# Heads of a gated linear attention: small fp32 steps regrouped between the large products on TensorE

## The chip, the cores and the metric

One core of one Trainium2 chip runs the whole program. The metric is the device time of one execution in microseconds (us). A profiled execution gives the trace; the engines are TensorE (PE; PEld is its weight load), VectorE (DVE), ScalarE (ACT), GpSimd (POOL) and SyncE (SP, which issues DMAs).

## What is computed

One layer of a decoder with two branches, for 1024 prompt tokens and 64 sample tokens (8 sequences of 8). A normalised input `xn` is multiplied by one wide weight matrix. Its columns are split into a recurrent branch, the q, k, v and gate columns of a gated linear attention with 4 heads (key width 128, value width 256), a low-rank forget gate, and two merge gates. The change lies in the heads. Of the reference:

```python
g = jax.nn.log_sigmoid((a_lo @ w_a2 + b_a)) / GATE_NORM      # per key dimension
b = jnp.cumsum(gc, axis=2)                                     # within a chunk
diff = b[:, :, :, None, :] - b[:, :, None, :, :]
decay = jnp.exp(jnp.where(causal[:, :, None], diff, -jnp.inf))
att = jnp.einsum('bhtd,bhsd,bhtsd->bhts', qc, kc, decay)
o = (jnp.einsum('bhts,bhsv->bhtv', att, vc) + jnp.einsum('bhtd,bhdv->bhtv', qc * jnp.exp(b), S))
S_new = (jnp.exp(b_last[:, :, 0, :])[..., None] * S + jnp.einsum('bhsd,bhsv->bhdv', kc * jnp.exp(b_last - b), vc))
o = o * lax.rsqrt(jnp.mean(o * o, axis=-1, keepdims=True) + EPS)
y_b = jnp.einsum('btv,vd->btd', o * gla_norm_g * jax.nn.silu(z_gla), w_gla_o)
```

## The kernel before

Tokens lie along the free axis, 1088 of them (padded to 1092) in three pieces of 364. A large product is a **job**: one 128-column block of the input weights against all tokens, 8 contraction blocks by 3 pieces. Numbers are fp32, split into a high and a low half, so each contraction block takes three matmuls (`split_product`, L825 to L827: high by high, high by low, low by high). One piece of a job is a **part**, 24 matmuls. A job needs its weights split: ScalarE copies the high half (`hi`, L1358), GpSimd subtracts to get the low half (`lo`, L756), and semaphore `lo_ok` lets TensorE begin (`start_job`). `hi` for a later job waits until the job that used the same buffer is done.

A head runs jobs 1 to 6 (k, two value halves, two gate halves, and the q of the next head); `part(c, bank, j)` is piece j of job c, in PSUM banks 0 to 2 (`bankA`) or 3 to 5 (`bankB`) by turns. Between the parts stand **small steps** that work on banks 6 and 7:

- `g0` to `g2`: the forget gate; `dg0`, `dg1`: the diagonals of the chunks' attention.
- `L0` to `L6` (`level`, L1047): attention between the two halves of blocks of 128, 64, 32, ... tokens, each with operands scaled for that level. L0 takes 16 matmuls of 64 columns, the others 32 matmuls of 32 columns.
- `vt0`, `vt1` (`transposes`, L1075) turn the two value halves, `kT` the scaled keys, each in three groups a, b, c (4, 4 and 1 token tiles); `att` (`turn`) turns the odd chunks of the attention matrix.
- `smp`, `Oa`, `Os`, `sKV`: the same for the sample tokens; `KV` (`outer`, L1082): the state's updates; `O00` to `O11` (`output`, L1090 and L1092): the outputs; `nrm`: the mean squares.

`head_steps` lists them in the order in which TensorE issues them, with the engine that drains each ("act" is ScalarE, "dve" is VectorE). Step n uses bank 6 + n mod 2, so `c_step` makes TensorE wait until step n-2 is drained (`drained_at(h, INDEX[name] - 2)`). TensorE's order is written out by hand in the loop over `HEADS`; the small steps that stand next to each other there form one **block** between large matmuls.

VectorE runs, for the levels (`dve_head`): operands of level l (`level_operands`, L2225 and two of L2227; they need ScalarE's exponentials of that level and, from l = 2 on, that TensorE is done with level l-2), then the distances of level l+2 (`distance`, L2211), then the masked copy of level l-1 out of PSUM into `att` (`keep_level`, two of L2246), which drains it. TensorE's `level(l)` waits for the operands by `lev_qk`. Then come the scaled keys (`kt`), the sample's copies, the first gate product into `keep` (L2301), the state's updates (L2309 to L2316), the sample's keys (L2320 to L2330), and the second gate product (L2348). ScalarE's order (`act_head`) interleaves the exponentials (`level_exp`), the copies of finished jobs (`vT`, L1644, L1656), `hi`, and the drains of the transposes (`token_tiles`, L1602).

Of the kernel before, what the change touches and what calls it, by code (L numbers as in the profile page):

```python
# [33 lines left out]
ALU = mybir.AluOpType  # L34
# [4 lines left out]
KT = D // P  # L39
# [92 lines left out]
def head_steps():  # L132


    steps = [("g0", "act"), ("g1", "act"), ("g2", "act"), ("dg0", "dve"), ("dg1", "dve")]
    steps += [("L0", "dve"), ("L1", "dve"), ("L2", "dve"), ("vt0a", "act"), ("vt0b", "act"), ("vt0c", "act")]
    steps += [("L3", "dve"), ("L4", "dve"), ("L5", "dve"), ("L6", "dve")]
    steps += [("vt1a", "act"), ("vt1b", "act"), ("vt1c", "act"), ("smp", "dve")]
    steps += [("kTa", "act"), ("kTb", "act"), ("kTc", "act"), ("att0", "act"), ("att1", "act")]
    steps += [(f"KV{n}", "dve") for n in range(NCHUNK // 2)]  # L140
    steps += [("O00", "act"), ("O01", "act"), ("Oa", "act"), ("O10", "act"), ("O11", "act"), ("Os0", "act"), ("Os1", "act")]
    steps += [(f"nrm{j}", "act") for j in range(PIECES)]
    steps += [(f"sKV{n}", "dve") for n in range(NSEQ // 2)]
    return steps


def build(nc, t, out):
    ctx = ExitStack()
    with ctx:
# [19 lines left out]
        a = [o_const]  # L169
# [283 lines left out]
        def emptied(h, name):  # L453
            return drained_at(h, INDEX[name])
# [367 lines left out]
        def _(pe):  # L822
# [193 lines left out]
            for h in range(HEADS):  # L1016
# [20 lines left out]
                def level(l):  # L1037
                    pe.wait_ge(s["lev_qk"], h * len(LEVELS) + (l + 1))

                    wide = max(LEVELS[l], WIN)  # L1040
                    swap = LEVELS[l] >= WIN

                    def emit(b):
                        for i in range(PAIRS):
                            for g in range(P // wide):
                                o = (g ^ 1 if swap else g) * wide
                                ins = pe.matmul(ps[g * wide:(g + 1) * wide, b, i * P + o:i * P + o + wide],  # L1047
                                                qk[:, l % 2, 2 * i * P + g * wide:2 * i * P + (g + 1) * wide],
                                                qk[:, l % 2, (2 * i + 1) * P + o:(2 * i + 1) * P + o + wide], start=True, stop=True)
                        return ins  # L1050
                    c_step(f"L{l}", emit)
# [13 lines left out]
                def transposes(prefix, src, groups):  # L1065

                    for name in groups:
                        g = "abc".index(name)

                        def emit(b):  # L1070
                            if g == 2:
                                pe.sem_inc(s["passed"], 1)
                            for n in range(4 * g, min(4 * g + 4, TTILES)):
                                nr = P if n < NCHUNK else STOK
                                ins = pe.transpose(ps[0:nr, b, (n % 4) * P:(n % 4 + 1) * P], src[:, n * P:n * P + nr], ident[:, :])  # L1075
                            return ins
                        c_step(prefix + name, emit)

                def outer(n):
                    def emit(b):  # L1080
                        for c in range(2):
                            ins = pe.matmul(ps[:, b, c * DV:(c + 1) * DV], kT[:, 2 * n + c, :], vv[:, 2 * n + c, :], start=True, stop=True)  # L1082
                        return ins
                    c_step(f"KV{n}", emit)
# [13 lines left out]
                def part(c, b, j, ks=range(KT)):  # L1098
                    ins = piece(N_GLA + c, b, xn, j, ks)
                    if j == PIECES - 1 and ks[-1] == KT - 1:  # L1100
                        ins.then_inc(s["job_done"], 1)
# [33 lines left out]
                def start_job(c):  # L1135
                    pe.wait_ge(s["lo_ok"], 6 * h + (N_GLA + c + 1))
# [17 lines left out]
                diagonal(0)  # L1154
                diagonal(1)
                part(2, bankA, 1)
                level(0)
                part(2, bankA, 2)
                level(1)
                start_job(3)  # L1160
                part(3, bankB, 0)
                level(2)
                pe.wait_ge(s["vT_ok"], 2 * h + 1)
                transposes("vt0", vT, "a")
                part(3, bankB, 1, EARLY)
                transposes("vt0", vT, "bc")
                part(3, bankB, 1, LATE)
                level(3)
                part(3, bankB, 2)
                level(4)  # L1170

                start_job(4)
                part(4, bankA, 0)
                level(5)
                part(4, bankA, 1)
                level(6)
                pe.wait_ge(s["vT_ok"], 2 * h + 2)
                transposes("vt1", vT, "a")
                part(4, bankA, 2, EARLY)
                transposes("vt1", vT, "bc")  # L1180
                part(4, bankA, 2, LATE)
                c_step("smp", sample_levels)
                pe.wait_ge(s["kt_ok"], h + 1)
                transposes("kT", kt, "a")
                start_job(5)
                part(5, bankB, 0)
                transposes("kT", kt, "bc")
                pe.wait_ge(*emptied(h, "L6"))
                part(5, bankB, 1, range(0, 2))
                turn(0)  # L1190
                part(5, bankB, 1, range(2, 4))
                turn(1)
                pe.wait_ge(*emptied(h, "kTc"))
                outer(0)
                outer(1)
                part(5, bankB, 1, LATE)
                outer(2)
                outer(3)
                part(5, bankB, 2)
                pe.wait_ge(s["qb_ok"], h + 1)  # L1200
                for g in range(2):

# [6 lines left out]
                        c_step("Oa", sample_state)  # L1209
                pe.wait_ge(s["sel_ok"], 1)  # L1210
                pe.wait_ge(*emptied(h, "Oa"))
                start_job(6)
                pe.wait_ge(s["zg_silu"], 2 * h + (ONE + 1))
                part(6, bankA, 0, range(0, 1))
                sample_output(0)
                part(6, bankA, 0, range(1, 2))
                sample_output(1)
                part(6, bankA, 0, range(2, KT))
                part(6, bankA, 1, range(0, 3))
# [132 lines left out]
        def _(act):  # L1352
# [236 lines left out]
            def act_head(h, last):  # L1589
# [59 lines left out]
                key = lambda c, n, nr: kT[0:nr, c:c + n, :]  # L1649
                token_tiles("vt0", value0, "a")  # L1650
                level_exp(4)
                token_tiles("vt0", value0, "bc")
                level_exp(5)
                level_exp(6)
                job_at(3)
                act.activation(p3(vT[:, :]), slot3(bankB), ACT.Copy).then_inc(s["vT_ok"], 1)  # L1656
                hi(3 * h, N_GLA + 5)
# [236 lines left out]
        def _(dve):  # L1894
# [306 lines left out]
            def dve_head(h, last):  # L2201
# [103 lines left out]
                for n in range(NCHUNK // 2):  # L2305
# [4 lines left out]
                    else:  # L2310
# [5 lines left out]
                    dve.scalar_tensor_tensor(st[:, 2 * n + 1, :], st[:, 2 * n, :], dlast[:, 2 * n + 1:2 * n + 2], ps[:, b, DV:2 * DV],  # L2316
                                             ALU.mult, ALU.add).then_inc(s["c_dve"], 1)

                dve.wait_ge(s["smp_hi"], h + 1)
                dve.memset(skey[3 * SGRP:P, :, :].bitcast(F32), 0.0)  # L2320
                dve.memset(sval[3 * SGRP:P, :, :].bitcast(F32), 0.0)
# [22 lines left out]
                    dve.wait_ge(s["sq_hi"], 2 * h + (m + 1))  # L2344
                    dve.tensor_tensor(sqs[:, 0, cols], qk[:, 0, cols], sqs[:, 1, cols].bitcast(F32), ALU.subtract).then_inc(s["sq_lo"], 1)

                dve.wait_ge(s["zg_tanh"], 2 * h + 2)
                dve.scalar_tensor_tensor(p3(keep[:, 2 * h + 1, :]), p3(vT[:, :]), 1.0, slot3(bankB), ALU.add, ALU.mult).then_inc(s["zg_silu"], 1)  # L2348
                add_squares(0)
                add_squares(1)  # L2350
                squares_lo(0)
# [349 lines left out]
```

## Time and profile before

| | us |
|---|---|
| three runs | 1087.67, 1086.47, 1087.39 |
| their median | 1087.39 |
| the profiled execution | 1086.59 |
| its span, first to last instruction | 1084.9 |
| TensorE busy in the span | 1070.7 (99%) |
| VectorE busy | 730.0 (67%) |
| ScalarE busy | 497.0 (46%) |
| GpSimd busy | 231.0 (21%) |

The four heads run one after another from about 412 to 800 us. In the rows below, times count from the first instruction of the span. Matmuls overlap: their starts, not their durations, give the pace.

### The profile page before, as it was taken

The numbers are of one execution on the slowest core, as the hardware profiler recorded it, in microseconds if no ns is written. First come the engines' busy times: TensorE is split into PE (matmuls) and PEld (weight loads), VectorE is DVE, ScalarE is ACT, GpSimd is POOL, SyncE is SP. The second block draws the span as 40 slices with busy tenths as digits, with TensorE's granted clock in tenths as the row PEclk, the third lists the DMA queues.
The fourth block names the chain that finished last, engine by engine and source line by source line (L and its number), as shares of the span: only waits on it lengthen the run. The fifth ranks groups of instructions, "written<-read, shape, count | busy, mean of one in ns | idle before, by whom it ended". The sixth has DMA issues, their size and how long they took to land.

```text
span 1084.9 us, 19489 instructions
## 1 busy us (share of the span) xinstructions
PE 1070.7 (99%) x7825; PEld 1031.0 (95%) x7825; DVE 730.0 (67%) x961; ACT 497.0 (46%) x693; POOL 231.0 (21%) x151
## 2 busy tenths in 40 slices
PE   8999999999999999999999999999999999999997
PEld 8999999999999999999999999999999999999886
DVE  6777888989644434854864694476479657666885
ACT  6455555567433325346545644554464233112533
POOL 5531222211111122111220121021021222121121
PEclk9999999999999999999999999999999999999999
DMA  7212222225233322202300321131014246345321
GB/s 230 57 39 64 64 64 64 64 60 166 81 99 101 101 80 69 75 20 64 100 21 21 93 70 40 53 91 40 21 63 163 78 156 228 120 139 175 120 95 77
DMA packets 101870, 95.62 MB, mean 88 GB/s; under 512 B 4504, under 2 KB 89368, under 8 KB 101800
## 3 DMA queue, kind: packets, MB, share of 16 engines
q1 hardware_dynamic: 92904, 85.70, 25.4%
q10 hardware_dynamic: 8896, 8.91, 2.5%
q8 instruction: 53, 0.87, 0.3%
q14 instruction: 17, 0.14, 0.0%
HBM read 73.01 MB, written 21.60 MB: 87 GB/s over the span
## 4 chain that ended last, share of the span: by engine, by line
PE 55%; issue 36%; POOL 4%; DVE 3%; DMA 1%; ACT 0%; POOLq 0%; SPq 0%; DVEq 0%; ACTq 0%
PE ps L825 11%; PE ps L826 11%; PE ps L827 11%; PE ps L1002 5%; PE ps L1003 5%; PE ps L1004 5%; POOL wlo L756 4%; PE ps L1321 2%; PE ps L1322 2%; PE ps L1323 2%; DVE act_h L2405 1%; PE ps L947 1%; DMA ngb<-in_norm_g 1%; DMA raw<-in_w_lru_o 0%; PE ps L852 0%
## 5 line engine op out<-in xcount | busy, mean ns | idle before, releaser
L825 PE MATMUL ps<-xn,whi 128*128 128x364 f32 (+1 forms) x1056 | 355.2, 336 | 1.1 <-DVE xn L1909 1.1
L827 PE MATMUL ps<-xn,wlo 128*128 128x364 f32 (+1 forms) x1056 | 346.2, 328 | 0.0
L826 PE MATMUL ps<-xn,whi 128*128 128x364 f32 (+1 forms) x1056 | 346.0, 328 | 0.0
L756 POOL TENSOR_TENSOR wlo<-raw,whi 128x1024 fp32r<-128x1024 f32 x54 | 150.0, 2778 | 577.0 <-ACT whi L1358 576.9
L825 PEld LDWEIGHTS ps<-xn,whi 128*128 128x128 f32 x1056 | 198.6, 188 | 4.5 <-issue 1.4
L826 PEld LDWEIGHTS ps<-xn,whi 128*128 128x128 f32 x1056 | 198.7, 188 | 0.2
L827 PEld LDWEIGHTS ps<-xn,wlo 128*128 128x128 f32 x1056 | 198.4, 188 | 0.0
L1358 ACT ACTIVATE whi<-raw 128x1024 fp32r<-128x1024 f32 x52 | 54.7, 1051 | 58.9 <-DMA raw<-in_w_lru_o 42.6
L799 POOL TENSOR_TENSOR wlo<-raw,whi 128x512 fp32r<-128x512 f32 x27 | 37.2, 1381 | 171.0 <-ACT whi L1512 171.0
L825 PE MATMUL ps<-act_h,whi 128*128 128x364 f32 (+1 forms) x192 | 63.0, 328 | 0.8 <-DVE act_h L2405 0.8
L826 PE MATMUL ps<-act_h,whi 128*128 128x364 f32 (+1 forms) x192 | 63.0, 328 | 0.0
L827 PE MATMUL ps<-act_h,wlo 128*128 128x364 f32 (+1 forms) x192 | 62.9, 328 | 0.0
L1002 PE MATMUL ps<-tf,whi 128*128 128x272 f32 x192 | 55.4, 288 | 0.1
L1003 PE MATMUL ps<-tf,whi 128*128 128x272 f32 x192 | 55.5, 289 | 0.0
L1004 PE MATMUL ps<-tf,wlo 128*128 128x272 f32 x192 | 55.3, 288 | 0.0
L1977 DVE SCALAR_TENSOR_TENSOR xc<-xbuf,vec,xc 128x1024 f32<-128x1024 f32 (+1 forms) x48 | 49.3, 1090 | 0.0
L1512 ACT ACTIVATE whi<-ps 128x512 fp32r<-128x512 f32 x36 | 21.4, 598 | 59.5 <-PE ps L1004 32.3
L1002 PE MATMUL ps<-xn,whi 128*128 128x272 f32 x144 | 41.5, 288 | 0.0
L1003 PE MATMUL ps<-xn,whi 128*128 128x272 f32 x144 | 41.5, 288 | 0.0
L1004 PE MATMUL ps<-xn,wlo 128*128 128x272 f32 x144 | 41.4, 288 | 0.0
L1512 ACT ACTIVATE whi<-raw 128x512 fp32r<-128x512 f32 x27 | 17.0, 631 | 49.1 <-PE ps L1004 36.7
L2246 DVE COPY_PREDICATED att<-lmask,ps 128x256 f32<-128x256 uint16 x56 | 26.0, 531 | 19.9 <-PE ps L1047 19.3
(371 smaller groups left out, 2335.2 us busy)
## 6 DMA issues: line engine op xcount, KB each, us to landing
raw<-in_w_in SPq DMA_DIRECT2D x56, 512.0 KB, 4.0
branch_a_in<-keep SPq DMA_DIRECT2D x8, 546.0 KB, 3.5
hzs<-branch_a_in SPq DMA_DIRECT2D x8, 546.0 KB, 5.7
mal<-gate_a SPq DMA_DIRECT2D x8, 544.0 KB, 3.7
xt<-in_x_prompt SPq DMA_DIRECT2D x8, 512.0 KB, 7.2
st<-in_state_gla ACTq DMA_DIRECT2D x4, 1024.0 KB, 5.5
out<-st ACTq DMA_DIRECT2D x4, 1024.0 KB, 4.6
raw<-in_w_gla_o SPq DMA_DIRECT2D x8, 512.0 KB, 4.7
```

The lines of the kernel that those rows point to most:

```text
L756: pool.tensor_tensor(wlo[:, c % 2], raw[:, c % 2], whi[:, c % 2].bitcast(F32), ALU.subtract).then_inc(s["lo_ok"], 1)
L799: pool.tensor_tensor(wlo[form_slot(f)], weights_of(f), whi[form_slot(f)].bitcast(F32), ALU.subtract).then_inc(s["fa_lo"], 1)
L825: pe.matmul(dst, wh, mh, start=first, stop=False)
L826: pe.matmul(dst, wh, ml, start=False, stop=False)
L827: return pe.matmul(dst, wl, mh, start=False, stop=last)
L1002: pe.matmul(dst, wh, mh, start=first and k == 0, stop=False, skip_group_check=True)
L1003: pe.matmul(dst, wh, ml, start=False, stop=False, skip_group_check=True)
L1004: ins = pe.matmul(dst, wl, mh, start=False, stop=(k == KH - 1), skip_group_check=True)
L1358: act.activation(whi[:, c % 2], raw[:, c % 2], ACT.Copy).then_inc(s["hi_ok"], 1)
L1512: act.activation(whi[form_slot(f)], weights_of(f), ACT.Copy).then_inc(s["f_hi"], 1)
L1977: ins = dve.scalar_tensor_tensor(dst, src, wk, dst, ALU.mult, ALU.add)
L2246: ins = dve.copy_predicated(dst, mask, src)
```

## The change

TensorE's order in a head is regrouped. L0 moves behind the third part of job 2, directly ahead of L1. The value transposes go singly: `vt0b` with L3, `vt0c` with L4, `vt1a` with L5, `vt1b` with L6, `vt1c` with `smp`; `kTa` and `kTb` stand together, `kTc` with `att0`, `att1` with KV0, KV1 with KV2, KV3 with the outputs, and `Os0` with the last output. Groups of small steps between large matmuls, from the diagonals to `Os1`: 18 before, 14 after. `head_steps` follows the new order, and with it which step shares a bank with which. ScalarE drains `vt0c` behind the exponentials of levels 5 and 6. VectorE does the second gate product ahead of the sample's keys instead of behind them.

```diff
-    steps += [("L0", "dve"), ("L1", "dve"), ("L2", "dve"), ("vt0a", "act"), ("vt0b", "act"), ("vt0c", "act")]
-    steps += [("L3", "dve"), ("L4", "dve"), ("L5", "dve"), ("L6", "dve")]
-    steps += [("vt1a", "act"), ("vt1b", "act"), ("vt1c", "act"), ("smp", "dve")]
+    steps += [("L0", "dve"), ("L1", "dve"), ("L2", "dve"), ("vt0a", "act"), ("vt0b", "act"), ("L3", "dve"), ("vt0c", "act"), ("L4", "dve")]
+    steps += [("L5", "dve"), ("vt1a", "act"), ("L6", "dve"), ("vt1b", "act"), ("vt1c", "act"), ("smp", "dve")]
...
                 part(2, bankA, 1)
+                part(2, bankA, 2)
                 level(0)
-                part(2, bankA, 2)
                 level(1)
                 start_job(3)
                 part(3, bankB, 0)
                 level(2)
                 pe.wait_ge(s["vT_ok"], 2 * h + 1)
                 transposes("vt0", vT, "a")
-                part(3, bankB, 1, EARLY)
-                transposes("vt0", vT, "bc")
-                part(3, bankB, 1, LATE)
+                part(3, bankB, 1)
+                transposes("vt0", vT, "b")
                 level(3)
                 part(3, bankB, 2)
+                transposes("vt0", vT, "c")
                 level(4)
                 start_job(4)
                 part(4, bankA, 0)
                 level(5)
+                pe.wait_ge(s["vT_ok"], 2 * h + 2)
+                transposes("vt1", vT, "a")
                 part(4, bankA, 1)
                 level(6)
-                pe.wait_ge(s["vT_ok"], 2 * h + 2)
-                transposes("vt1", vT, "a")
-                part(4, bankA, 2, EARLY)
-                transposes("vt1", vT, "bc")
-                part(4, bankA, 2, LATE)
+                transposes("vt1", vT, "b")
+                part(4, bankA, 2)
+                transposes("vt1", vT, "c")
                 c_step("smp", sample_levels)
-                pe.wait_ge(s["kt_ok"], h + 1)
-                transposes("kT", kt, "a")
                 start_job(5)
                 part(5, bankB, 0)
-                transposes("kT", kt, "bc")
+                pe.wait_ge(s["kt_ok"], h + 1)
+                transposes("kT", kt, "ab")
+                part(5, bankB, 1, EARLY)
+                transposes("kT", kt, "c")
                 pe.wait_ge(*emptied(h, "L6"))
-                part(5, bankB, 1, range(0, 2))
                 turn(0)
-                part(5, bankB, 1, range(2, 4))
+                part(5, bankB, 1, LATE)
                 turn(1)
                 pe.wait_ge(*emptied(h, "kTc"))
                 outer(0)
+                part(5, bankB, 2, range(0, 3))
                 outer(1)
-                part(5, bankB, 1, LATE)
                 outer(2)
+                part(5, bankB, 2, range(3, KT))
                 outer(3)
-                part(5, bankB, 2)
...
+                sample_output(0)
                 start_job(6)
                 pe.wait_ge(s["zg_silu"], 2 * h + (ONE + 1))
-                part(6, bankA, 0, range(0, 1))
-                sample_output(0)
-                part(6, bankA, 0, range(1, 2))
+                part(6, bankA, 0, range(0, 2))
                 sample_output(1)
...
                 token_tiles("vt0", value0, "a")
                 level_exp(4)
-                token_tiles("vt0", value0, "bc")
+                token_tiles("vt0", value0, "b")
                 level_exp(5)
                 level_exp(6)
+                token_tiles("vt0", value0, "c")
...
+                dve.wait_ge(s["zg_tanh"], 2 * h + 2)
+                dve.scalar_tensor_tensor(p3(keep[:, 2 * h + 1, :]), p3(vT[:, :]), 1.0, slot3(bankB), ALU.add, ALU.mult).then_inc(s["zg_silu"], 1)
                 dve.wait_ge(s["smp_hi"], h + 1)
...
-                dve.wait_ge(s["zg_tanh"], 2 * h + 2)
-                dve.scalar_tensor_tensor(p3(keep[:, 2 * h + 1, :]), p3(vT[:, :]), 1.0, slot3(bankB), ALU.add, ALU.mult).then_inc(s["zg_silu"], 1)
                 add_squares(0)
```

## Rows read from the trace of the kernel before

**Rows 1.** The page, busy time of each engine, share, instructions.

```profile
PE 1070.7 (99%) x7825; PEld 1031.0 (95%) x7825; DVE 730.0 (67%) x961; ACT 497.0 (46%) x693; POOL 231.0 (21%) x151
```

**Rows 2.** Waits of TensorE: who waited for whom, us in total, times, longest.

```profile
PE ps L1075 <- DVE att L2246: 1.1, 4, 0.3
```

**Rows 3.** Timeline of TensorE, third head: start, us, engine, line, operation.

```profile
624.82 0.33 PE L827 MATMUL ps<-xn,wlo 128*128 128x364 f32 x1
625.08 0.69 PE L1047 MATMUL ps<-qk 128*64 128x64 f32 x16
625.69 0.43 PE L825 MATMUL ps<-xn,whi 128*128 128x360 f32 x1
625.96 0.33 PE L826 MATMUL ps<-xn,whi 128*128 128x360 f32 x1
...
629.57 0.32 PE L827 MATMUL ps<-xn,wlo 128*128 128x360 f32 x1
...
634.78 0.66 PE L1075 MATMUL ps<-ident,vT 128*128 128x128 f32 x4
```

**Rows 4.** Timeline of VectorE, third head, levels 0 to 2.

```profile
628.53 0.77 DVE L2246 COPY_PREDICATED att<-lmask,ps 128x256 f32<-128x256 uint16 x2
629.20 0.68 DVE L2225 TENSOR_TENSOR qk<-kb,dd 128x512 f32<-128x512 f32 x1
629.79 0.76 DVE L2227 TENSOR_TENSOR qk<-qb,dd 128x256 f32<-128x256 f32 x2
630.58 1.29 DVE L2211 TENSOR_TENSOR dd<-gb 128x1088 f32<-128x1088 f32 x1
631.79 0.78 DVE L2246 COPY_PREDICATED att<-lmask,ps 128x256 f32<-128x256 uint16 x2
```

**Rows 5.** Timeline of TensorE: two groups of five transposes, the first one waiting.

```profile
637.11 0.33 PE L827 MATMUL ps<-xn,wlo 128*128 128x364 f32 x1
637.72 0.77 PE L1075 MATMUL ps<-ident,vT 128*128 128x128 f32 x5 [0.28 <-DVE att L2246]
638.24 0.41 PE L825 MATMUL ps<-xn,whi 128*128 128x364 f32 x1
...
656.79 0.33 PE L827 MATMUL ps<-xn,wlo 128*128 128x360 f32 x1
656.96 0.71 PE L1075 MATMUL ps<-ident,vT 128*128 128x128 f32 x5
657.42 0.41 PE L825 MATMUL ps<-xn,whi 128*128 128x360 f32 x1
```

**Rows 6.** Timelines of VectorE and TensorE: drains of L2 and L3.

```profile
636.91 0.75 DVE L2246 COPY_PREDICATED att<-lmask,ps 128x256 f32<-128x256 uint16 x2
...
640.42 0.46 PE L1047 MATMUL ps<-qk 128*32 128x32 f32 x32
...
641.16 0.77 DVE L2246 COPY_PREDICATED att<-lmask,ps 128x256 f32<-128x256 uint16 x2 [0.70 <-PE ps L1047]
```

**Rows 7.** Timelines of GpSimd and VectorE where they meet, third head.

```profile
632.04 2.41 POOL L756 TENSOR_TENSOR wlo<-raw,whi 128x1024 fp32r<-128x1024 f32 x1 [5.90 <-ACT whi L1358]
633.03 1.97 DVE L2225 TENSOR_TENSOR qk<-kb,kt 128x512 f32<-128x512 f32 x1 [0.45 <-ACT kt L1615]
...
646.56 0.69 DVE L2225 TENSOR_TENSOR qk<-kb,dd 128x512 f32<-128x512 f32 x1
647.15 2.67 POOL L756 TENSOR_TENSOR wlo<-raw,whi 128x1024 fp32r<-128x1024 f32 x1 [12.71 <-ACT whi L1358]
647.16 2.95 DVE L2227 TENSOR_TENSOR qk<-qb,dd 128x256 f32<-128x256 f32 x2
```

**Rows 8.** Timelines of VectorE and TensorE: a state update, output `O00` begins, `O01` begins.

```profile
674.10 0.48 DVE L2316 SCALAR_TENSOR_TENSOR st<-st,dlast,ps 128x256 f32<-128x256 f32 x1
...
677.08 0.60 PE L1090 MATMUL ps<-att,vv 128*128 128x128 f32 x4
...
678.64 0.61 PE L1090 MATMUL ps<-att,vv 128*128 128x128 f32 x4
```

## Prediction

> **What bounds the kernel now.** I read the busy times first: TensorE is busy for 1070.7 of 1084.9 us [rows 1], so nothing is gained but by taking time out of its own stream or by removing one of its waits, and every new wait of it is paid in full. Second, the table of waits, cut to TensorE: after the start it hardly waits. One entry lies in the part that the change touches: the transposes at L1075 wait four times, once a head, for L2246, VectorE's masked copy of a level into `att` [rows 2]. Third, the timeline of the third head (605 to 702 us), engine by engine; the four heads repeat one another, so one is worked out and multiplied by four.
>
> How to read TensorE's timeline: a large product (L825 to L827) starts every 0.166 us, 24 of them make a part, about 3.95 us. What a small block costs is the time from the last large start before it to the second large start after it, less two plain steps (0.33). For L0 that is 625.96 - 624.82 - 0.33 = 0.81 us [rows 3].
>
> The point to see before the change is costed: the banks of PSUM 6 and 7 are used by turns, so step n waits until step n-2 has been drained. `vt0a` is two places behind L1 before and after the change, and so it needs L1 drained by VectorE (the second L2246 pair). Now that pair ends at 631.79 + 0.78 = 632.57 [rows 4], and `vt0a` starts at 634.78 [rows 3]: 2.21 us to spare. The whole question is what becomes of these 2.21 us.
>
> **Part 1: joining small blocks.** The large parts and the small products stay the same in number; 18 small blocks a head become 14. What does a border cost? After a transposition block, nothing: five transposes put off the next large start by 657.42 - 656.79 - 0.17 = 0.46 us, and that one runs 0.41 instead of 0.33, in all 0.54 or 0.11 each, which is also the step inside the block ((0.71 - 0.27)/4) [rows 5]. So regrouping transposes (`vt0`, `vt1`, `kT`, `att`) is worth nothing by this row. A level's block does pay: its first product comes 0.26 after the last large one instead of 0.17 (625.08 against 624.82), and after it the second large start comes 0.27 after the first instead of 0.166 (625.96 against 625.69): 0.09 + 0.10 [rows 3]. Only one such pair of borders goes, between L0 and L1; L3, L4 and `smp` only exchange the large product ahead of them for a transpose. The bounds for L0 with L1 are 0.10 (they use the array in different shapes, 128x64 and 128x32, so one border may stay) and 0.20; I take **0.15**. For the other regroupings, which the trace doesn't show in the new order, I take 0, with bounds of 0.1 either way a head.
>
> The Trainium skill, "TensorEngine Tiling (Array Packing)", Key Properties, says that changing the tiling mode drains TensorE. By that rule the border between L0 and L1 stays and the join is worth 0.10. The trace shows the 0.09 on the way in for both shapes, but no row has one shape behind the other.
>
> **Part 2: the wait that goes.** `vt0b` starts at 637.72, where 637.11 + 0.17 = 637.28 would be its turn. It waits for the drain of L2, two steps before. Against the undisturbed five transposes, from last large to next large start, it is (638.24 - 637.11) - (657.42 - 656.79) = **0.50** a head [rows 5]. With `vt0b` a whole part (3.95) behind `vt0a` instead of half a part, this wait should go; the check comes after part 3.
>
> **Part 3: L0 goes one part later, and VectorE behind it.** This is the term that decides. Nothing of VectorE's order changes here: masked copy of L0, operands of level 2 (L2225 and two L2227), distance of level 4 (L2211), masked copy of L1 [rows 4]. That chain takes 632.57 - 628.53 = 4.04 us, and its head now starts when VectorE gets to it. In the new order:
>
> (a) Part 2 of job 2 is done without L0's block ahead of it, 0.81 us earlier: its last large start is 629.57 - 0.81 = 628.76 [rows 3]. L0 starts 0.26 later, 629.02, and ends 0.69 later (its own row), 629.71. VectorE starts a masked copy 0.28 after the level's last product where it was waiting (640.42 + 0.46 = 640.88, copy at 641.16) [rows 6]: 629.99. That is 1.46 later than 628.53.
>
> (b) Alone this would bring L1's drain to 632.57 + 1.46 = 634.03. `vt0a`'s own turn is 634.78 - 0.15 = 634.63. It would just hold, with 0.60 to spare.
>
> (c) But GpSimd comes between. Its subtraction L756 for job 4 now starts at 632.04, behind the end of the distance at 631.87: it misses this chain by 0.17 us [rows 4, 7]. It hangs on job 2 (end of part 2, then ScalarE's copy of `vT` and of `whi`), so it comes 0.81 earlier, 631.23, while the chain comes 1.46 later: operands of level 2 run from 629.20 + 1.46 = 630.66 to 632.01. GpSimd then asks 0.57 us into the operands. The same meeting stands in the trace: at 647.15 it asks 0.59 after L2225 of level 6 began at 646.56, and the L2227 pair takes 2.95 us instead of 0.76 [rows 4, 7]. The price is **2.19**. Bounds: 1.29 (at 633.03, where GpSimd had been running for 1 us, L2225 took 1.97 for 0.68) and a whole GpSimd instruction, 2.41 [rows 4, 7]. I take 2.19, because the phase agrees to 0.02 us; and the result is not sensitive to the phase, since from 630.66 to 633.3 VectorE has nothing but operations that read two SBUF tiles.
>
> The Trainium skill, "SBUF — State Buffer", Who interferes with whom, says that a DVE instruction with two SBUF inputs and a GpSimd instruction that reads SBUF shut each other out for a whole instruction, and that issue order decides who waits. By that rule the hit is sure here. The trace agrees at 647.16 with 2.95 us for the pair.
>
> (d) L1 is drained at 634.03 + 2.19 = 636.22; TensorE starts 0.05 behind a drain (637.72 against 636.91 + 0.75 = 637.66) [rows 5, 6]: 636.27. The wait is 636.27 - 634.63 = **1.64** a head. Queued behind it on TensorE: all the rest of the head.
>
> **What hides the rest.** The L2 drain: operands of level 3 (1.35 by the rows of level 2), distance 1.29 and a copy pair 0.75 from 636.22 on [rows 4, 6] give 639.6; `vt0b` comes a part later, at about 636.27 + 0.5 + 3.9 = 640.7: covered by 1 us. L3 to L6 then have a part each between their operands and their turn. The value gate's product (L2348) moved ahead on VectorE waits for ScalarE's tanh, which needs job 5 alone; behind it queue memsets and `skeys`, whose reader on TensorE stands two whole parts later: nothing. With KV3 directly ahead of the outputs, `O01` waits for KV3's two updates (0.48 each), some 1.2 behind the block's end with the way there; `O00` lies between with 678.64 - 677.08 = 1.56 [rows 8]: covered, with little over. ScalarE's `vt0c` copy behind two exponentials and `Os0` ahead of job 6 move nothing that is due. No DMA moves.
>
> **Sum.** A head: -0.15 - 0.50 + 1.64 = +0.99; four heads: **+4.0 us**. The profiled execution took 1086.59 (span 1084.9) and would take 1090.6; it lies 0.8 under the median of the runs shown, 1087.39, so the forecast on that scale is **1091.4**. Its own range: 1.29 instead of 2.19 belongs to a rival below; with 2.41, and the joins between -0.05 and -0.30, a head is +0.8 to +1.3, 1090.6 to 1092.7.
>
> **Rivals.**
> - No collision (chance 0.08): VectorE's queued instructions keep the shared access until its next pause. Place: L2227 of level 2, 631.2. Then the spare 0.60 of (b) holds, `vt0a` doesn't wait, a head gains 0.65: 1087.39 - 2.6 = 1084.8, faster. It decides at a hit under 0.60 (no wait) and, for the whole sum, at 0.60 + 0.65 = 1.25. Against it: 2.95 for 0.76 in back-to-back instructions at 647.16 [rows 7].
> - A part of the hit (0.09): GpSimd gets in earlier, under the masked copy, and costs 1.29. The wait is 0.74, a head +0.09: 1087.8, no change.
> - The joins give more (0.09): every one of the four borders that go is worth 0.19 as a level's is. A head: -0.76 - 0.50 + 1.64 = +0.38, 1088.9, within 0.2%. Against it: rows 5.
> - A second wait beside the first (0.09), at `O01` or `vt0b`, of 0.1 to 0.4 a head: 1091.8 to 1093.0. For it: the small cover of `O01`.
> - The joins do nothing and there is no wait either, old or new (0.02): 1087.39 - 2.0 = 1085.4.
>
> **How the numbers follow.** The forecast, 0.63, lies at 1090.6 to 1092.7. The range of 8 in 10 takes it, the bigger joins and most of the second wait: 1088.4 to 1092.9; left out are the two weaker collisions and the last case. 0.2% of this kernel, 2.2 us, is about what a measurement can tell from no change. Slower by more: forecast 0.63, second wait 0.09, and a third of the bigger joins, 0.03: 0.75. Within: the partial hit 0.09, the rest of the bigger joins 0.06 and the last case 0.02: 0.17. Faster: no collision, 0.08.
>
> **What would show it.** In the table of waits, L1075 waiting for L2246 four times with about 1.5 each instead of 0.3 idle (the table counts from the modelled end of the product before); in VectorE's timeline an L2227 pair of level 2 of some 2.9 us across GpSimd's L756; L0 and L1 as one block of about 1 us; `vt0b` without a wait. The forecast is wrong if level 2's L2227 pair keeps its 0.76.

## The result: 0.4% slower, and the profile after

| | before | after |
|---|---|---|
| median of the runs | 1087.22 us (1086.47 to 1087.99, 6 runs) | 1091.32 us (1090.51 to 1091.84, 6 runs) |
| ratio, 95% interval | | 1.0038 [1.0028, 1.0047] |
| profiled execution, its span | 1086.59, 1084.9 | 1091.32, 1089.6 |
| TensorE busy | 1070.7 | 1069.7 |

The forecast was 1091.4 us, and the time came to 1091.32. A right time can come from wrong steps, so the rows are read one by one. In two of the experiments below, e3 and e4, one execution each (1301.27 and 1164.6 us, at a granted clock of 0.753 and 0.851 where all others had 0.998 or 0.999) is left out of the median. The line numbers of the kernel after are one lower than those of before (L1075 became L1074, L2246 became L2245, L2227 became L2226, L756 became L755), and two lower in a part of ScalarE's code (L1358 became L1356, L1615 became L1613).

The page after, busy time of each engine (rows 1 of before). TensorE's own work became 1.0 us shorter while the span became 4.7 us longer, so the loss is waiting:

```profile
PE 1069.7 (98%) x7825; PEld 1031.5 (95%) x7825; DVE 732.6 (67%) x961; ACT 497.2 (46%) x693; POOL 231.1 (21%) x151
```

The waits of TensorE after (who waited for whom: us in total, times, longest), the entry that answers to rows 2. Four waits still, one a head, for the same line of VectorE (now its copy of L1, for which `vt0a` waits; before it was the copy of L2, for which `vt0b` waited), with 6.5 us instead of rows 2's total:

```profile
PE ps L1074 <- DVE att L2245: 6.5, 4, 1.6
```

TensorE's timeline after, third head (start, us, engine, line, operation, in brackets the idle time before it and who ended it); it answers to rows 3. L0 and L1 are one row of 48 products now; L2 follows a part later, and `vt0a` stands idle behind it for 1.64 us; `vt0b`, the last row, has no idle time:

```profile
630.80 0.32 PE L826 MATMUL ps<-xn,wlo 128*128 128x360 f32 x1
631.05 1.07 PE L1046 MATMUL ps<-qk 128*64 128x64 f32 x48
632.05 0.43 PE L824 MATMUL ps<-xn,whi 128*128 128x364 f32 x1
632.33 0.33 PE L825 MATMUL ps<-xn,whi 128*128 128x364 f32 x1
...
635.99 0.33 PE L826 MATMUL ps<-xn,wlo 128*128 128x364 f32 x1
636.27 0.46 PE L1046 MATMUL ps<-qk 128*32 128x32 f32 x32
638.36 0.63 PE L1074 MATMUL ps<-ident,vT 128*128 128x128 f32 x4 [1.64 <-DVE att L2245]
638.75 0.42 PE L824 MATMUL ps<-xn,whi 128*128 128x364 f32 x1
639.00 0.32 PE L825 MATMUL ps<-xn,whi 128*128 128x364 f32 x1
...
642.82 0.60 PE L1074 MATMUL ps<-ident,vT 128*128 128x128 f32 x4
```

VectorE's timeline after in the same stretch (rows 4). The chain is the same five rows in the same order, but the third, level 2's pair L2226, takes 2.96 us. The last row is the copy of L2, for which `vt0b` waits:

```profile
631.98 0.78 DVE L2245 COPY_PREDICATED att<-lmask,ps 128x256 f32<-128x256 uint16 x2 [1.32 <-PE ps L1046]
632.66 0.68 DVE L2224 TENSOR_TENSOR qk<-kb,dd 128x512 f32<-128x512 f32 x1
633.25 2.96 DVE L2226 TENSOR_TENSOR qk<-qb,dd 128x256 f32<-128x256 f32 x2
636.25 1.29 DVE L2210 TENSOR_TENSOR dd<-gb 128x1088 f32<-128x1088 f32 x1
637.46 0.76 DVE L2245 COPY_PREDICATED att<-lmask,ps 128x256 f32<-128x256 uint16 x2
...
640.72 0.78 DVE L2245 COPY_PREDICATED att<-lmask,ps 128x256 f32<-128x256 uint16 x2
```

GpSimd's timeline after (rows 7). Its subtraction starts at 633.27, 0.02 behind the pair, and is over at 635.93; the pair ends 0.28 behind it:

```profile
633.27 2.66 POOL L755 TENSOR_TENSOR wlo<-raw,whi 128x1024 fp32r<-128x1024 f32 x1 [5.08 <-ACT whi L1356]
```

The pair's row holds two instructions. In narrower windows VectorE's timeline shows them apart: the first, which began 0.02 ahead of the subtraction, takes 0.42, and only the second is held:

```profile
633.25 0.42 DVE L2226 TENSOR_TENSOR qk<-qb,dd 128x256 f32<-128x256 f32 x1
...
633.59 2.62 DVE L2226 TENSOR_TENSOR qk<-qb,dd 128x256 f32<-128x256 f32 x1
```

### The profile page after: what moved, and what is told of

It reads as the page before. It is cut to its first block, busy times and chain, and to the rows that moved or that the text cites. A ratio compares the mean times of both kernels' runs of the same rounds, so it can differ in the third digit from the quotient of the medians.

```text
span 1089.6 us, 19493 instructions
## 1 busy us (share of the span) xinstructions
PE 1069.7 (98%) x7825; PEld 1031.5 (95%) x7825; DVE 732.6 (67%) x961; ACT 497.2 (46%) x693; POOL 231.1 (21%) x151
## 4 chain that ended last, share of the span: by engine, by line
PE 55%; issue 36%; POOL 4%; DVE 2%; DMA 1%; ACT 0%; POOLq 0%; SPq 0%; DVEq 0%; ACTq 0%
PE ps L824 11%; PE ps L825 11%; PE ps L826 11%; PE ps L1001 5%; PE ps L1002 5%; PE ps L1003 5%; POOL wlo L755 4%; PE ps L1319 2%; PE ps L1320 2%; PE ps L1321 2%; DVE act_h L2404 1%; PE ps L946 1%; DMA xt<-in_x_prompt 1%; DMA raw<-in_w_lru_o 1%; PE ps L851 0%
## 5 line engine op out<-in xcount | busy, mean ns | idle before, releaser
L755 POOL TENSOR_TENSOR wlo<-raw,whi 128x1024 fp32r<-128x1024 f32 x54 | 149.6, 2771 | 582.2 <-ACT whi L1356 582.1
L1356 ACT ACTIVATE whi<-raw 128x1024 fp32r<-128x1024 f32 x52 | 54.6, 1050 | 59.8 <-DMA raw<-in_w_lru_o 43.5
L2245 DVE COPY_PREDICATED att<-lmask,ps 128x256 f32<-128x256 uint16 x56 | 26.0, 530 | 22.5 <-PE ps L1046 22.1
```

The lines of the kernel that those rows point to most:

```text
L755: pool.tensor_tensor(wlo[:, c % 2], raw[:, c % 2], whi[:, c % 2].bitcast(F32), ALU.subtract).then_inc(s["lo_ok"], 1)
L1356: act.activation(whi[:, c % 2], raw[:, c % 2], ACT.Copy).then_inc(s["hi_ok"], 1)
L2245: ins = dve.copy_predicated(dst, mask, src)
```

## The experiments

The theory is that of the prediction: moving L0 a part later brings VectorE's level-2 operands under GpSimd's subtraction, the hit of some 2.2 us passes the spare 0.6 us, and `vt0a` waits for the rest. The rival is that the wait comes from the lateness alone, or from the regrouped transposes. Each experiment names its own edit; a ratio is against the kernel before, run beside it (median 1087.38 for e1 to e4, 1087.54 for e5 to e7, 1087.56 for e8 and e9).

**e1: the change with L0 back in its old place.**

```diff
                 part(2, bankA, 1)
-                part(2, bankA, 2)
                 level(0)
+                part(2, bankA, 2)
                 level(1)
```

> The changed kernel with one thing undone: L0 stands again ahead of part 2 of job 2; all other regroupings stay. Theory (L0's lateness, with GpSimd's subtraction falling into level 2's operands behind it, makes the wait of vt0a): the wait of vt0a is gone, the old wait of vt0b (0.50 a head) stays gone, the join of L0 and L1 (0.15 a head) is lost: 1087.2 - 2.0 = 1085.2, and no entry of L1075's line waiting for VectorE's masked copy. Rival (the regrouping itself costs, by the borders from transposes to level blocks, and L0's place is innocent): about 1091.

Measured: 1085.68 us (1084.43 to 1086.89), ratio 0.9985 [0.9976, 0.9994]. The waits of TensorE hold no entry of L1074 for L2245 any more. TensorE's timeline of e1 shows `vt0a` and `vt0b`, neither with an idle time before it:

```profile
634.21 0.66 PE L1074 MATMUL ps<-ident,vT 128*128 128x128 f32 x4
...
638.72 0.60 PE L1074 MATMUL ps<-ident,vT 128*128 128x128 f32 x4
```

VectorE's timeline of e1: GpSimd still hits, but the victim is the first operation of level 3, as in the kernel before (rows 7), and the L2 drain behind it, which ends at 636.33 + 0.76 = 637.09, now has 1.63 us to spare, as `vt0b` comes at 638.72:

```profile
632.46 1.96 DVE L2224 TENSOR_TENSOR qk<-kb,kt 128x512 f32<-128x512 f32 x1 [0.46 <-ACT kt L1613]
...
636.33 0.76 DVE L2245 COPY_PREDICATED att<-lmask,ps 128x256 f32<-128x256 uint16 x2
```

So the place of L0 makes the whole loss, 5.6 us between the two medians, and the rest of the change is a gain.

**e2: the kernel before with L0 alone moved next to L1.**

```diff
                 part(2, bankA, 1)
-                level(0)
                 part(2, bankA, 2)
+                level(0)
                 level(1)
```

> The kernel before with one thing of the change: L0 moved behind part 2 of job 2, next to L1. Theory: vt0a waits 1.64 a head as in the changed kernel, and vt0b, here only half a part behind vt0a, waits for L2's drain as well, 0.8 instead of 0.5 (drain at 639.6 in the third head's clock, its turn at 638.8): -0.15 + 1.64 + 0.33 = +1.8 a head, 1094.5. Rival (the other regroupings are what costs): 1087.2 - 0.6 = 1086.6.

Measured: 1095.14 us (1093.74 to 1095.6), ratio 1.0069 [1.0056, 1.0082]. With the transposes in their old groups both waits stand, the new one of `vt0a` and the old one of `vt0b` (now 0.54 idle for the 0.28 of rows 5), eight in all. The waits of TensorE in e2:

```profile
PE ps L1075 <- DVE att L2246: 8.6, 8, 1.6
```

TensorE's timeline of e2, the two of the third head:

```profile
640.40 0.63 PE L1075 MATMUL ps<-ident,vT 128*128 128x128 f32 x4 [1.64 <-DVE att L2246]
...
643.55 0.77 PE L1075 MATMUL ps<-ident,vT 128*128 128x128 f32 x5 [0.54 <-DVE att L2246]
```

The same 1.64 with the old grouping: the new wait hangs on the place of L0, not on the regrouped transposes.

**e3: the change, with GpSimd's work released later.** L0 stays where the change put it. Only ScalarE's copy that GpSimd's subtraction for job 4 waits for is issued three steps later in ScalarE's order: behind the exponentials of level 3, the drain of `vt0a` and the exponentials of level 4.

```diff
                 act.activation(p3(vT[:, :]), slot3(bankA), ACT.Copy).then_inc(s["vT_ok"], 1)
-                hi(3 * h, N_GLA + 4)
                 level_exp(3)
...
                 level_exp(4)
+                hi(3 * h, N_GLA + 4)
                 token_tiles("vt0", value0, "b")
```

> The changed kernel, but ScalarE copies the high half of job 4's weights (and so GpSimd subtracts the low half) behind the exponentials of level 4 instead of ahead of those of level 3: L0 is as late as in the changed kernel, GpSimd is out of level 2's operands. Theory (the hit by GpSimd is the deciding 2.19): L1 is drained 0.6 ahead of vt0a's turn, no wait, 1087.2 - 2.6 = 1084.6; level 2's two L2227-type operations take 0.75. Rival (L0's lateness alone makes the wait): vt0a still waits over a us a head, about 1091.

Measured: 1084.3 us, ratio 0.9972 [0.9961, 0.9984]. This is the run that tells the theory from its rival: the lateness of L0 is kept in full, and the wait is gone. VectorE's timeline of e3, the same five steps; the pair takes 0.75:

```profile
628.99 0.78 DVE L2245 COPY_PREDICATED att<-lmask,ps 128x256 f32<-128x256 uint16 x2 [1.32 <-PE ps L1046]
629.67 0.68 DVE L2224 TENSOR_TENSOR qk<-kb,dd 128x512 f32<-128x512 f32 x1
630.26 0.75 DVE L2226 TENSOR_TENSOR qk<-qb,dd 128x256 f32<-128x256 f32 x2
631.05 1.29 DVE L2210 TENSOR_TENSOR dd<-gb 128x1088 f32<-128x1088 f32 x1
632.26 0.77 DVE L2245 COPY_PREDICATED att<-lmask,ps 128x256 f32<-128x256 uint16 x2
...
636.99 2.94 DVE L2226 TENSOR_TENSOR qk<-qb,dd 128x256 f32<-128x256 f32 x2
```

The last row is where GpSimd went: it now meets the pair of level 4, whose product on TensorE starts some 8 us later, and costs nothing. TensorE's and GpSimd's timelines of e3, `vt0a` without idle time and the subtraction at its new place:

```profile
633.00 0.33 PE L826 MATMUL ps<-xn,wlo 128*128 128x364 f32 x1
633.26 0.46 PE L1046 MATMUL ps<-qk 128*32 128x32 f32 x32
633.65 0.66 PE L1074 MATMUL ps<-ident,vT 128*128 128x128 f32 x4
634.06 0.41 PE L824 MATMUL ps<-xn,whi 128*128 128x364 f32 x1
634.31 0.33 PE L825 MATMUL ps<-xn,whi 128*128 128x364 f32 x1
...
637.05 2.59 POOL L755 TENSOR_TENSOR wlo<-raw,whi 128x1024 fp32r<-128x1024 f32 x1 [11.86 <-ACT whi L1356]
```

L1's copy ends at 632.26 + 0.77 = 633.03 and `vt0a` starts at 633.65: 0.62 to spare, where step (b) of the prediction had 0.60.

**e4: the change, with the value gate's second product back behind the sample keys on VectorE.** This takes away what the prediction costed at nothing.

```diff
-                dve.wait_ge(s["zg_tanh"], 2 * h + 2)
-                dve.scalar_tensor_tensor(p3(keep[:, 2 * h + 1, :]), p3(vT[:, :]), 1.0, slot3(bankB), ALU.add, ALU.mult).then_inc(s["zg_silu"], 1)
                 dve.wait_ge(s["smp_hi"], h + 1)
...
+                dve.wait_ge(s["zg_tanh"], 2 * h + 2)
+                dve.scalar_tensor_tensor(p3(keep[:, 2 * h + 1, :]), p3(vT[:, :]), 1.0, slot3(bankB), ALU.add, ALU.mult).then_inc(s["zg_silu"], 1)
                 add_squares(0)
```

> The changed kernel with VectorE's second gate product put back behind the sample's keys. It was costed at nothing as it moved ahead; this asks what the move covers. Theory: with KV3 directly ahead of the outputs, VectorE would come to the gate product 3.7 later, ScalarE's drain of Oa waits for it, and O11, which uses Oa's bank, waits some 0.9 a head: +3.6, 1094.9. Rival (it hides anyway): 1091.3.

Measured: 1095.45 us, ratio 1.0073 [1.006, 1.0086], that is 4.1 above the change. A wait that neither kernel had appears in the waits of TensorE in e4:

```profile
PE ps L1089 <- ACT vT L1694: 2.5, 4, 0.7
```

The timelines of VectorE, ScalarE and TensorE in e4 show its chain: the product ends at 689.28, ScalarE's copy, which writes the tile that the product reads, starts 0.11 later, and the output `O11` that needs the copied bank follows at 690.04:

```profile
688.00 1.28 DVE L2347 SCALAR_TENSOR_TENSOR keep<-vT,ps 128x1092 f32 x1
...
689.39 0.60 ACT L1694 ACTIVATE vT<-ps 128x512 f32<-128x512 f32 x1 [2.37 <-PE ps L1091]
...
690.04 0.49 PE L1089 MATMUL ps<-att,vv 128*128 128x128 f32 x2 [0.68 <-ACT vT L1694]
```

The bracket of L1694 names a TensorE product, because one ended just then; by the code the copy waits for the gate product's semaphore and for `Oa`, and `Oa` had long been done. In the change `O11` starts 1.89 after `O10`; here `O10` starts at 687.32, so the turn was 689.21, and `O11` starts 0.83 late. Its own first step then takes 0.33 instead of 0.22, and `Os1` behind it starts 691.93 - 687.32 = 4.61 after `O10` where it is 3.67 in the change: 0.94 a head, 3.8 in four of the 4.1 between the medians.

**e5: the change, with VectorE copying L1 ahead of the distance of level 4.** This gives back 1.29 us of the chain behind the hit and leaves the hit alone.

```diff
                     level_operands(l)
+                    if l == 2:
+                        keep_level(1)
                     if l + 2 < len(LEVELS):
                         distance(l + 2)
...
-                    keep_level(l - 1)
+                    if l != 2:
+                        keep_level(l - 1)
```

> The changed kernel with VectorE's masked copy of L1 ahead of the distances of level 4 instead of behind them, nothing else. Theory (vt0a waits for the end of VectorE's chain L0 copy, level 2's operands with GpSimd's hit, distance, L1 copy): the chain is a distance (1.29) shorter, the wait falls from 1.70 to 0.4 a head: 1091.3 - 5.1 = 1086.2, while level 2's L2227-type pair still takes 2.9. Rival (vt0a waits for something that only coincides with the copy, as ScalarE or the weights of job 4): no change, 1091.3.

Measured: 1086.50 us, ratio 0.9988 [0.9979, 0.9997]. VectorE's and TensorE's timelines of e5: the pair is still hit, and the wait falls from 1.64 to 0.31, by 1.33 where the distance takes 1.28:

```profile
631.28 2.96 DVE L2226 TENSOR_TENSOR qk<-qb,dd 128x256 f32<-128x256 f32 x2
634.16 0.76 DVE L2245 COPY_PREDICATED att<-lmask,ps 128x256 f32<-128x256 uint16 x2
634.82 1.28 DVE L2210 TENSOR_TENSOR dd<-gb 128x1088 f32<-128x1088 f32 x1
...
635.06 0.63 PE L1074 MATMUL ps<-ident,vT 128*128 128x128 f32 x4 [0.31 <-DVE att L2245]
```

**e6: the change, with GpSimd's work released earlier by one ScalarE copy.** The prediction claimed that the price does not hang on the phase of the meeting; this run moves the phase.

```diff
                 job_at(2)
-                act.activation(p3(vT[:, :]), slot3(bankA), ACT.Copy).then_inc(s["vT_ok"], 1)
                 hi(3 * h, N_GLA + 4)
+                act.activation(p3(vT[:, :]), slot3(bankA), ACT.Copy).then_inc(s["vT_ok"], 1)
```

> The changed kernel with ScalarE's copy of job 4's high half ahead of its copy of vT instead of behind it: GpSimd asks 1.0 sooner, during VectorE's masked copy of L0 or at the start of level 2's operands. Theory (any meeting in this stretch costs VectorE most of a GpSimd instruction): level 2's first operation takes the hit instead of the last, some 1.9 to 2.1 instead of 2.2; vt0a waits 1.4 to 1.6 a head, 1090.5. Rival (the hit of 2.2 depends on the phase at which GpSimd asks): a hit under 0.6, no wait, 1084.6 to 1085.

Measured: 1090.70 us, ratio 1.003 [1.0018, 1.0041]. The timelines of GpSimd, VectorE and TensorE in e6: the subtraction comes in one operation earlier and hits L2224 instead, which takes 2.74 for 0.68:

```profile
632.09 2.41 POOL L755 TENSOR_TENSOR wlo<-raw,whi 128x1024 fp32r<-128x1024 f32 x1 [4.27 <-ACT whi L1356]
...
632.31 2.74 DVE L2224 TENSOR_TENSOR qk<-kb,dd 128x512 f32<-128x512 f32 x1
...
637.87 0.63 PE L1074 MATMUL ps<-ident,vT 128*128 128x128 f32 x4 [1.52 <-DVE att L2245]
```

The hit is 2.06 instead of 2.21, the idle time 1.52 instead of 1.64. This earlier release is no way out; the later one of e3, which lets the chain pass, is.

**e7: the kernel before with e3's move alone.**

```diff
                 act.activation(p3(vT[:, :]), slot3(bankA), ACT.Copy).then_inc(s["vT_ok"], 1)
-                hi(3 * h, N_GLA + 4)
                 level_exp(3)
...
                 level_exp(4)
+                hi(3 * h, N_GLA + 4)
                 token_tiles("vt0", value0, "bc")
```

> The kernel before with the change of e3 alone: ScalarE copies job 4's high half behind the exponentials of level 4. Theory: in the kernel before too the wait of vt0b came from GpSimd, which held level 3's first operation for 1.29 (1.97 for 0.68) ahead of L2's drain; without it L2 is drained about 1.3 sooner and the 0.50 a head is gone: 1087.3 - 2.0 = 1085.3, no wait of L1075 for VectorE. The difference to e3 is then what the regrouping itself is worth, 0.2 a head. Rival (the old wait came from VectorE's load alone, and only the regrouping removes it): 1087.3.

Measured: 1085.70 us, ratio 0.9982 [0.9973, 0.9991]. The waits of TensorE hold no entry of L1075 for L2246. The timelines of VectorE and TensorE in e7 show `vt0b` without idle time and level 3's first operation back at 0.68 (1.97 in rows 7):

```profile
631.89 0.68 DVE L2225 TENSOR_TENSOR qk<-kb,kt 128x512 f32<-128x512 f32 x1
...
636.72 0.71 PE L1075 MATMUL ps<-ident,vT 128*128 128x128 f32 x5
```

So the move that saves the change also removes the wait that the kernel before already had. But two things went from VectorE's way here: GpSimd's hit, and 0.45 us in which that operation waited for ScalarE's exponentials (the bracket in rows 7), which now run ahead of the moved copy. Each could have made the old wait; e8 and e9 take away one alone.

**e8: the kernel before, ScalarE's copy moved behind level 3's exponentials only**: the 0.45 us go, the hit stays.

```diff
                 act.activation(p3(vT[:, :]), slot3(bankA), ACT.Copy).then_inc(s["vT_ok"], 1)
-                hi(3 * h, N_GLA + 4)
                 level_exp(3)
+                hi(3 * h, N_GLA + 4)
```

> The kernel before, with ScalarE's copy for GpSimd's job-4 subtraction one place later, behind level 3's two exponentials. In e7 two things went from VectorE's way to L2's copy: GpSimd's hit, and 0.45 us in which level 3's first operand waited for those exponentials. This run takes away the second alone. Theory, the hit makes the old wait of vt0b: VectorE starts level 3 at once (L2225 0.68), GpSimd asks some 0.5 us later and hits level 3's L2227 pair (about 2.9 instead of 0.75); L2's copy ends about 0.35 later than in the kernel before, vt0b still waits for L2246, about 0.3 a head more: 1088.8 us. Rival, the 0.45 us make the wait: it goes, 1085.4 us.

Measured: 1088.71 us (1087.7 to 1089.87), ratio 1.0008 [0.9999, 1.0017]; the time alone can't be told from no change, but it isn't the rival's 1085.4. The waits of TensorE in e8, and VectorE's timeline with the pair of level 3:

```profile
PE ps L1075 <- DVE att L2246: 2.3, 4, 0.6
```

```profile
634.56 2.94 DVE L2227 TENSOR_TENSOR qk<-qb,kt 128x256 f32<-128x256 f32 x2
```

The wait is still there, and grew from rows 2's 0.3 to 0.6, though the exponentials are early: GpSimd now comes in at the pair and costs 2.19 instead of the 1.29 of rows 7.

**e9: the kernel of e7, with level 3's exponentials held back to their old time**: the hit goes, the 0.45 us stay. Against the kernel before:

```diff
                 act.activation(p3(vT[:, :]), slot3(bankA), ACT.Copy).then_inc(s["vT_ok"], 1)
-                hi(3 * h, N_GLA + 4)
+                act.wait_ge(s["lev_d"], h * len(LEVELS) + 5)
                 level_exp(3)
...
                 level_exp(4)
+                hi(3 * h, N_GLA + 4)
                 token_tiles("vt0", value0, "bc")
```

> The kernel of e7 with level 3's exponentials held back until VectorE has done the distance of level 4, which is when they began in the kernel before. This run takes away GpSimd's hit alone. Theory, the hit makes the old wait of vt0b: about 0.45 us idle stays ahead of level 3's L2225, which takes 0.68 and not 1.97; L2's copy ends 1.3 us earlier than in the kernel before, some 0.9 us ahead of vt0b's turn: no wait of L1075 for L2246, 1085.6 us. Rival, the 0.45 us make the wait: it stays at about 0.3 idle a head, 1087.4 us.

Measured: 1085.70 us (1085.17 to 1086.71), ratio 0.9982 [0.9973, 0.9991], the time of e7, and no wait of the transposes for the masked copy. VectorE's timeline of e9, whose line numbers are one higher: the idle time stays, the operation takes 0.69:

```profile
633.13 0.69 DVE L2226 TENSOR_TENSOR qk<-kb,kt 128x512 f32<-128x512 f32 x1 [0.60 <-ACT kt L1615]
```

So the old wait was GpSimd's hit too, and not the late exponentials.

**The best of these kernels** is e3, the change plus ScalarE's later copy: 1084.3 us, 0.9972 [0.9961, 0.9984] of before. What the change itself adds to that is the distance between e3 and e7: by the ratios 0.0010, some 1.1 us, with intervals that overlap, so the times alone don't settle it. By the traces, all small blocks of the third head from the diagonals to `Os1`, each counted as in the prediction, add up to 21.79 in e3 and 22.01 in e7, neither with a wait in them: 0.22 a head or 0.9 in four.

## Why the prediction was right, step by step

**The decisive chain, part 3.** (a) L0 and with it VectorE's chain came later as worked out: its copy of L0 starts 631.98 - 630.80 = 1.18 behind the last large start ahead of L0, and 629.99 - 628.76 = 1.23 had been forecast; (b) left 0.60 to spare, and e3, where the chain runs undisturbed, has 0.62. (c) GpSimd asked 633.27 - 632.66 = 0.61 us behind the start of L2224, 0.57 had been forecast; the pair took 2.96, against 0.75 undisturbed in e3, a hit of 2.21 where 2.19 was taken. (d) The wait: from the last large start to the second large start after it, less 0.33, L2 with `vt0a` cost 639.00 - 635.99 - 0.33 = 2.68 in the change and 634.31 - 633.00 - 0.33 = 0.98 in e3. The difference, 1.70, stands for the forecast 1.64. TensorE starts 0.14 behind the drain (638.36 against 637.46 + 0.76 = 638.22), where 0.05 had been taken from rows 5 and 6; that is about what the term lacks. The idle time in the table of waits is 1.6 a head, where the prediction had said about 1.5.

The claim that the phase matters little held in e6: one operation earlier cost 2.06. It holds for operations queued one behind the other, as here; in rows 7 VectorE came 0.99 behind the subtraction's start, and the price was 1.29. The rivals without a hit or with a part of it have no support in the change, in e2, e5 or e6: the pair, or the operation ahead of it, was hit for 2.06 to 2.21 in each.

The Trainium skill, "SBUF — State Buffer", Who interferes with whom, says that such a VectorE instruction and a GpSimd instruction that reads SBUF shut each other out, for a whole instruction and by the order of issue. The trace agrees: an undisturbed pair of 0.75 became 2.96 across a subtraction of 2.66, its first instruction, issued ahead, ran in 0.42, and the second ended 0.28 behind the subtraction. The runs show the cause: the move in e3 touches nothing that this pair or the copy behind it depends on except the release of the subtraction. It moves two things of ScalarE's with it, and neither lengthens such an operation: in the change L2224 takes 0.68 (632.66) beside ScalarE's copy of the weights (632.13 to 633.18), and in e3 it takes 0.68 (629.67) beside the exponentials (629.14 to 630.28).

**The wait that went, part 2.** It went: `vt0b` has no idle time in the change, as the copy of L2 ends at 640.72 + 0.78 = 641.50, 1.32 ahead of it (1 us had been forecast). The size, 0.50, agrees with e7, which removes that wait alone: 0.50 x 4 = 2.0 forecast by it, 1.84 between the medians. What the prediction missed is its cause. It treated the wait as one of distance, half a part too close, and that is what the change mends; e7 to e9 show that the copy was late in the first place because GpSimd had hit level 3's operand: the wait goes where the hit goes (e7, e9) and stays where only ScalarE's lateness goes (e8). The row was at hand: rows 7 hold the 1.97, and the prediction used it only as the lower bound for a price. So two remedies were open for the old wait, and one of them moves a single ScalarE instruction.

**The joins, part 1.** L0 with L1 as one block cost 632.33 - 630.80 - 0.33 = 1.20 us; apart they cost 0.81 for L0 by the prediction's working and 630.48 - 629.57 - 0.33 = 0.58 for L1, from rows 3 and the second large start behind L1 in TensorE's timeline before, below: 1.39. So the join gave about 0.20, the upper bound, where 0.15 was taken. The other regroupings came to 0.02 a head in all (0.22 less 0.20); 0 was taken, and the rival of four borders worth 0.19 each is out. The Trainium skill, "TensorEngine Tiling (Array Packing)", Key Properties, says that a change of the tiling mode drains TensorE; that would leave the border between two shapes and make the join worth 0.10 by the estimate in the prediction. The measured 0.20 speaks against a border of that size here.

```profile
630.48 0.32 PE L826 MATMUL ps<-xn,whi 128*128 128x364 f32 x1
```

**What was costed at nothing.** `O01` has the little cover that was named: KV3's second update ends at 681.38 and `O01` starts at 681.66 in the rows below, no wait in the table. The value gate's product ahead of the sample keys costs nothing, as said, but e4 shows that it isn't a neutral move: left where it was, it would make `O11` wait and cost 0.94 a head. The prediction named what queues behind the moved product, and not who would have waited for it where it stood.

VectorE and TensorE after, KV3's second update, the gate product behind it and `O01`'s start (rows 8):

```profile
680.90 0.48 DVE L2315 SCALAR_TENSOR_TENSOR st<-st,dlast,ps 128x256 f32<-128x256 f32 x1
681.30 1.28 DVE L2319 SCALAR_TENSOR_TENSOR keep<-vT,ps 128x1092 f32 x1
...
681.66 0.61 PE L1089 MATMUL ps<-att,vv 128*128 128x128 f32 x4
```

**The sum.** With the measured terms a head is -0.22 - 0.50 + 1.70 = +0.98, four heads +3.9; forecast was +4.0, and the medians differ by 4.10. The terms that were off, 0.07 for the joins and 0.06 for the wait, nearly cancel, which is luck. So is the agreement of the times to 0.1 us: single runs of the kernel after lie up to 1.3 us apart, and the forecast stood on a median of 1087.39 where six runs give 1087.22.

## What to carry to other kernels

Before a step is moved, work out for the engine that drains it which of its instructions will then stand beside another engine's long one that holds them up, as GpSimd's subtraction does here, and compare the full hit with the spare time of the next reader. When TensorE waits for a drain, look up that chain for an operation that takes several times its usual duration: the cheap remedy may be the release of the disturbing instruction (here one ScalarE copy moved three places down, worth 1.8 us on the kernel before and 7.0 us on the change) and not the order of the products. A product that frees a tile for another engine belongs in the order by the due time of that engine, even where nobody waits for it yet.

## What had not been expected of the hardware

- Going from L0's 64-column products straight to L1's 32-column ones shows no cost of its own: 48 products ran 1.07 us and the block cost 1.20, against 0.81 and 0.58 apart, although each of the two shapes pays about 0.09 on the way in from the large products and 0.10 on the way out.
- One GpSimd instruction a head, of 2.4 to 2.7 us, made the waits of both kernels at two different VectorE instructions (1.97 and 2.96 us for 0.68 and 0.75); where it met an operand that was not due soon (2.94 in e3, level 4), the same hit cost nothing.
- In every meeting shown, the VectorE instruction that is held ends a fixed time behind the subtraction: 0.28 to 0.29 us for the second of the 128x256 pair (the change, e3, rows 7 at 647.16) and 0.55 for the 128x512 one (e6, rows 7 at 633.03). So the price can be worked out from where the subtraction ends and which instruction it holds.
